# One expert instead of two in each step of the expert stages, with other distances and ring sizes

### Which function is being tuned?

```python
def peer_ffn(h, w_q, subkeys, u_tab, v_tab):
    ...
    def expert_block(args):
        xt, e, g = args
        act = jax.nn.gelu(jnp.einsum('td,tkd->tk', xt, jnp.take(u_tab, e, axis=0)), approximate=False) * g
        return jnp.einsum('tk,tkd->td', act, jnp.take(v_tab, e, axis=0))
```

### What does the change do?

A step holds one expert, so there are twice as many steps. The distances between the links of the pipeline stay at one to four steps, which are now as many experts instead of twice as many. V rows are asked for three experts behind the U rows instead of six. The eleven buffers of the small rings are dealt 5 to U and 6 to V instead of 4 and 7. `spare` goes from 12 to 24 steps and so stays at 24 experts.

```diff
-PAIR = 2
+PAIR = 1
 STEPS = KSEL // PAIR
 ALL_STEPS = STEPS * len(EXPERT_TILES)
 ALL_EXPERTS = PAIR * ALL_STEPS
 
 
 LAG_GELU, LAG_WTS, LAG_DIAG, LAG_SUM = 1, 2, 3, 4
-V_LAG = 6
+V_LAG = 3
 
 SMALL = 8
 
 TIGHT = 2
-U_SMALL, V_SMALL, U_MORE, V_MORE = 4, 7, 5, 3
+U_SMALL, V_SMALL, U_MORE, V_MORE = 5, 6, 5, 3
...
 def schedule():
     at = [0] * (ALL_STEPS + LAG_SUM)
     begin = [PLACE[("begin", m)] for m in range(4)] + [len(WORK)]
-    spare = 12
+    spare = 24
```

### What does the profiler show before the change?

One profiled execution on the slowest core, in us unless ns is written; L12 is line 12 of the kernel. 1 busy time (PEld: TensorE's weight loads), 2 busy tenths in 40 slices (PEclk: granted clock), 3 DMA queues, 4 the chain that ended last, 5 costly groups with the idle time before them and its releaser, 6 DMA issues.

```text
span 3536.0 us, 29648 instructions
## 1 busy us (share of the span) xinstructions
PE 2635.8 (75%) x8956; PEld 1505.3 (43%) x8956; DVE 2095.3 (59%) x5138; ACT 677.4 (19%) x1797; POOL 1722.6 (49%) x1540
## 2 busy tenths in 40 slices
PE   6889974558777877667799988456886887666666
PEld 1467754222345554223366656222454554222222
DVE  2453335973775544874576745888554557946555
ACT  0022200111013311111144411111143211111111
POOL 0000001645665545574364434366674656777775
PEclk8789987779889989878999998677998889788878
DMA  5532323889999899887798787598998999999997
GB/s 193 181 132 90 114 107 134 319 289 359 418 400 362 342 369 376 322 320 288 289 327 297 267 325 270 195 348 308 417 417 320 362 405 393 328 350 365 358 358 302
DMA packets 262812, 1070.99 MB, mean 303 GB/s; under 512 B 29824, under 2 KB 30592, under 8 KB 233728
## 3 DMA queue, kind: packets, MB, share of 16 engines
q0 software_dynamic: 221184, 805.40, 60.7%
q1 hardware_dynamic: 38304, 253.14, 18.6%
q10 hardware_dynamic: 3168, 10.55, 0.8%
HBM read 1065.67 MB, written 3.31 MB: 302 GB/s over the span
## 4 chain that ended last, share of the span: by engine, by line
PE 43%; DVE 23%; DMA 11%; issue 9%; POOL 8%; another core or an unknown queue 5%; ACT 1%; SPq 0%; ACTq 0%; DVEq 0%; POOLq 0%
PE psum L631 10%; PE psum L719 9%; DMA wring<-in_wpack 8%; PE psum L707 6%; POOL ring L1593 5%; PE psum L879 4%; POOL work L1593 3%; DVE ring L1145 3%; PE psum L670 3%; DVE work L1145 2%; PE psum L858 2%; DVE work L1243 2%; PE psum L741 2%; DMA ring<-in_peer_v,experts 2%
## 5 line engine op out<-in xcount | busy, mean ns | idle before, releaser
L631 PE MATMUL psum<-ring,wdiag 128*128 128x512 f32 x1732 | 940.6, 686 | 446.3 <-ACT wdiag L925 241.3
L1593 POOL DMA_INDIRECT ring<-in_peer_u,experts x418 | 475.2, 1137 | 1015.3 <-DVE experts L1390 630.9
L1593 POOL DMA_INDIRECT ring<-in_peer_v,experts x583 | 650.3, 1115 | 511.7 <-PE psum L631 319.9
L631 PEld LDWEIGHTS psum<-ring,wdiag 128*128 128x128 f32 x1732 | 356.0, 217 | 933.9 <-issue 755.1
L1593 POOL DMA_INDIRECT work<-in_peer_u,experts x350 | 393.4, 1124 | 153.6 <-issue 99.1
L719 PE MATMUL psum<-work,wring 128*128 128x128 f32 (+1 forms) x2048 | 366.2, 338 | 49.3 <-DMA wring<-in_wpack 29.7
L719 PEld LDWEIGHTS psum<-work,wring 128*128 128x128 f32 x2048 | 328.3, 200 | 102.4 <-issue 73.8
L1145 DVE CUSTOM_DVE_ANT_0 work<-work 128x1024 f32<-128x1024 f32 x280 | 334.7, 1221 | 60.2 <-DMA work<-in_peer_u,experts 55.2
L631 PE MATMUL psum<-work,wdiag 128*128 128x512 f32 x500 | 285.3, 714 | 90.1 <-ACT wdiag L925 47.9
L707 PE MATMUL psum<-wring,work 128*128 128x512 f32 (+1 forms) x672 | 301.5, 610 | 20.7 <-DMA wring<-in_wpack 14.4
L1145 DVE CUSTOM_DVE_ANT_0 ring<-ring,work 128x1024 f32<-128x1024 f32 x232 | 278.0, 1221 | 52.1 <-DMA ring<-in_peer_u,experts 48.1
(11 more groups left out here) (181 smaller groups left out, 2676.4 us busy)
## 6 DMA issues: line engine op xcount, KB each, us to landing
wring<-in_wpack SPq DMA_DIRECT2D x220, 1024.0 KB
wring<-in_wpack SPq DMA_DIRECT2D x24, 512.0 KB
ring<-in_peer_v,experts POOLq DMA_INDIRECT x583
ring<-in_peer_u,experts POOLq DMA_INDIRECT x418
work<-in_peer_u,experts POOLq DMA_INDIRECT x350
work<-in_rows ACTq DMA_DIRECT2D x4, 1024.0 KB
wring<-in_wpack SPq DMA_DIRECT2D x4, 896.0 KB
work<-in_peer_v,experts POOLq DMA_INDIRECT x185
```

Source lines behind the costliest of these rows:

```text
L631: last = nc.tensor.matmul(psum[:, 6 + q, :], wdiag[:, SUM_NO[e] % SMALL, :], row(V_SLOT[e])[:, 512 * q:512 * (q + 1)], start=(e % KSEL == ...
L1593: pool.indirect_dma_start(row(slot), None, a[table], index).then_inc(got[slot], 16)
```

### How long did it take before?

| | |
|---|---|
| time, median of 3 runs | 3534.65 us (3521.16 to 3541.44) |
| the profiled execution's own time | 3537.8 us |
| its span | 3536.0 us |
| busy PE, PEld | 2635.8 us (75%), 1505.3 us (43%) |
| busy DVE, ACT, POOL | 2095.3 us (59%), 677.4 us (19%), 1722.6 us (49%) |
| bytes moved, mean rate | 1070.99 MB, 303 GB/s |
| share of the 16 DMA engines' span: gathers of rows, weights | 60.7%, 18.6% |
| mean granted clock of PE | 0.866 |

### What was expected?

It took DMA, 0.96 busy, to bound the stage with experts alone, and PE's order with the trunk to set more of the pace beside it. Its terms: 3535 - 16 - 16 + 14 + 1 = 3518 us, range 3465 to 3570.

### Faster or slower?

Run time went up by 2.4%.

| | before | after |
|---|---|---|
| time, median | 3522.13 us (10 runs, 3510.18 to 3541.44) | 3605.37 us (10 runs, 3595.67 to 3617.47) |
| ratio | | 1.0236, 95% interval 1.021 to 1.0262 |
| span of the profiled run | 3536.0 us | 3598.8 us |
| mean granted clock of PE | 0.866 | 0.866 |

The change makes the kernel 2.4% slower, about 83 us. First the windows of the kernel after that answer to the earlier trace rows: busy us of each engine, clock, DMA share, GB/s.

The account below looks back on a forecast made before the run.

Parts of the forecast that it names:

- The last stage stays as it is: With experts alone, DMA engines are 0.96 busy at 2.93 us for an expert; bytes do not change, so no gain.
- The shorter drain: Behind a tile, four experts drain instead of eight; trunk stages 2 and 3 begin earlier, 8 us each, 16 in all.
- the second place: Start of trunk stage 3, the second of two stages claimed to begin four experts earlier, for 8 us.
- V buffers come free sooner: V gathers into the fixed ring: a twentieth of POOL's 319.9 us wait becomes used DMA time, 16 us.
- The smaller and more numerous instructions: 384 more weight multiplies on DVE count 14 us of 60; 384 more gelus on ACT count 1 us of 78.
- ACT in order behind trunk items: Beside the trunk, ACT makes DVE wait some 125 us more, a third on the path: about 3560 us; slower had 0.24.
- PE's order with the trunk sets the pace: Beside the trunk, DMA share is 0.89 and 0.79 with tile 2; PE's order sets more of the pace, no size given.

### Why was the prediction wrong?

**The main cause.** The change took the kernel from 3522 to 3605 us, because PE's sum (L631) stands one step behind ACT's diagonal (L925), and a step went from two experts to one, so that PE could run ahead of ACT by half as much. Each engine works through one program order of trunk items and expert steps. When ACT is held up by a trunk item, PE runs on until it meets the first sum whose diagonal ACT has not made, and then its trunk work stands too, which holds up ACT and DVE in turn. With half the distance PE meets that point sooner: it waited 400 us for diagonals in place of 289 us, both without the first wait of the span. With the sum moved one step back and everything else of the change kept, the ratio to the kernel before went from 1.0236 to 1.0057. In the kernel before, taking that distance away altogether gave 1.0771. With the weight moved two steps further from the gelu instead, and one step kept between diagonal and sum, it stayed at 1.0178, so it isn't the whole length from dot to sum that counts. Over the seven changed kernels PE's wait for diagonals and the ratio to the kernel before rise together: 200, 260, 274, 356, 381, 400 and 665 us go with 1.0048, 1.0057, 1.0055, 1.0178, 1.0213, 1.0236 and 1.0771. DVE's wait for gelus doesn't do so: it is 215, 233, 173, 130, 233, 248 and 176 us.

The move of the sum shifts DVE's row additions (L1168) by the same step. They explain little of the 83 us: in the kernel after DVE idled 20 us before them in all, and 5 us with the sum one step later. Nor is the sum of PE's waits itself a loss of time: beside stage 3 it went from 22 to 42 us in a stretch that took 437 us before the change and 438 after.

**The last stage stays as it is: right in its rate.** 295 gathers in 430 us against 294. The stretch itself became 14 us shorter, with 7 fewer gathers and 12 fewer matmuls left for it.

**The shorter drain gives 8 us at each of two places, 16 in all: right ahead of stage 2, and too small; not shown at the second place.** The stretch from the last choice of stage 1 to the begin of stage 2 became 19 us shorter, 99 to 80 us. It goes with the distance: in the kernel with one expert for each step and the old distances of eight experts it took 96 us. I had put the second place ahead of stage 3; by the schedule it is the one ahead of the last tile alone. From the last choice of experts to the end of the span, the kernel before took 460 us, the kernel after 447, the one with the old distances 451, and the one with the old deal of the rings and the short distances 455, so this gain doesn't follow the distance. All of these are of one profile each.

**V buffers come free sooner and give 16 us: wrong.** POOL's wait for PE's sums before V gathers into the fixed ring rose from 320 to 408 us, and the DMA share in stage 1 went from 0.94 to 0.91. The rise is that of the V ring that was made one buffer shorter: with the rings dealt 4 and 7 again alone, the wait was 129 us, far less than before the change. But POOL's wait for dots before U gathers was 470 us then, 272 before the change, and the time stayed at 3604 us: the waiting moved to the other ring, and none of it became used DMA time. With the sum one step later the same wait was 458 us, in a kernel that lost only 0.6%. It says nothing of the pace.

**The smaller and more numerous instructions cost 15 us: about right in size, the mechanism not shown.** With one expert for each step but all the old distances in experts, the kernel took 1.0055 times the time before, 19 us with an interval of 11 to 28 us. The weights did take 61 us more of DVE (121 in place of 60), and the gelus 75 us more of ACT; that the loss is DVE's 61 us at its share of the chain was not tried.

**ACT in order behind trunk items was the rival, with 3560 us: the right place, the wrong link and too small a size.** It looked at DVE waiting for gelus, and that wait did grow by 125 us in all, 122 to 248 us, just the size that was named. That is luck in part: from 1700 to 2250 us it went from 21 to 59 us, nearly the tripling that was supposed, but over the whole span it began at 122 us and not at three times 21, and only doubled. And it is cheap. With the weight moved two steps further from the gelu, and diagonal and sum with it, it fell to 130 us, and the kernel stayed at 1.0178. With the two steps put between diagonal and sum instead, it stayed at 215 us, and the kernel came to 1.0048. (Both kernels had the rings dealt 4 and 7 and V rows asked for five experts behind U; the deal alone left the ratio at 1.0213.) So most of DVE's wait falls into time that it has to spare.

**The step that failed** is the one that said PE's order with the trunk sets the pace beside the trunk, and then had no term for what the change does to PE. The page before already gave PE's largest wait as the one for diagonals, 241 us in one group of L631 and 48 us in another, and the change halves the distance that keeps this wait small. It grew from 289 to 400 us without the first wait of the span, and one step more between diagonal and sum took back 1.8 of the 2.4%, some 63 us by the ratios, where the sum had nothing.

**What stays open.** With the sum one step later the kernel is still 0.6% slower than before. In its profile stage 1 took 551 us (549 before the change), stage 2 506 us (486), and the stretch ahead of stage 2 84 us (99). The count of steps costs about as much in the run with all old distances; whether it is the time of the small instructions, or ACT's table loads (before gelus 83 against 68, before L1048 56 against 42, in the kernel after), or the finer dealing between trunk items, was not tried. Why the stretch beside stage 3 lost nothing, with the same halved distance, stays open too.

### What carries over to other kernels?

When steps of a software pipeline are made smaller, its distances shrink in time even if their numbers stay. So a distance is better counted in time, against the hold-ups of the engine ahead (ACT stood 8.8 us behind a trunk item in the timeline shown), than in steps. Lengthen first the link whose late side is the engine that sets the pace: two more steps there brought the loss from 2.4% to 0.5%, and one alone to 0.6%; the same two at a link into an engine with time to spare only to 1.8%. And a wait whose length follows the length of a ring (POOL's 408 or 129 us, with the kernel at 3605 or 3604 us) is no sign of the cause.

### What did the runs show of the hardware?

A change between gelu and square root on ACT costs one load of 1.28 us, and the activation behind it starts at once: in the timeline the load at 2084.87 us is followed by the square root at 2086.16 us, 1.29 us later. The scaled copy that makes the diagonal needs no load: it starts at 2087.88 us, 0.11 us behind the gelu. The Trainium skill, "ScalarE: Activation LUTs", section "What ACT_TABLE_LOAD costs", gives the same 1283 ns for the load, and adds a drain of about 1380 ns, 2.66 us for a switch. Two switches stand here within 2.9 us, with an activation of 0.30 us between them, so no such drain shows, and the measurement decides. Twice as many gelus need few more loads: 83 against 68 before the gelus themselves, though 14 more stand before the trunk's activations of L1048 (56 against 42).
